# One layer of a hybrid SSD and attention decoder on 8 cores: fillings moved within the SSD step, gate sums and attention tails issued later

**Trace summary.** How to read it: one execution, slowest core, us unless ns; L and a number is a source line. 1 busy time by engine, 2 the same in 40 slices (tenths; PEclk the granted TensorE clock), 3 DMA queues, 4 the chain that set the end, 5 groups by cost and what they waited for, 6 DMA issues and landing times.

```text
span 3682.2 us, 45664 instructions; the slowest of 8 cores (3513.2 to 3682.2 us)
## 1 busy us (share of the span) xinstructions
PE 2945.8 (80%) x15182; PEld 1467.6 (40%) x15182; DVE 1468.6 (40%) x2316; ACT 1167.7 (32%) x1983; POOL 875.2 (24%) x926
## 2 busy tenths in 40 slices
PE   0799038767677678767659998999999999999588
PEld 0344024333333333222225543555555555555144
DVE  3567226454555524333311105433443443443053
ACT  2454314444544323444430004311320320330631
POOL 2210212333233404443420001211221220221023
PEclk9899558999897689888859998999999999999789
DMA  9520624111111011111024432333333333323145
GB/s 176 134 57 1 199 65 76 18 28 31 23 30 29 12 29 29 24 18 23 1 47 96 103 70 52 60 69 50 63 68 51 65 63 60 58 41 52 36 79 116
DMA packets 67906, 211.76 MB, mean 58 GB/s; under 512 B 8811, under 2 KB 28139, under 8 KB 62603
## 3 DMA queue, kind: packets, MB, share of 16 engines
q0 software_dynamic: 39872, 140.61, 22.7%
q1 hardware_dynamic: 27779, 67.96, 6.3%
HBM read 338.43 MB, written 10.70 MB: 95 GB/s over the span
## 4 chain that ended last, share of the span: by engine, by line
PE 72%; ACT 9%; DVE 6%; issue 5%; DMA 5%; POOL 2%; DVEq 0%; ACTq 0%; SPq 0%; POOLq 0%
PE psum L1865 21%; PE psum L1913 11%; PE psum L949 9%; PE psum L1786 8%; PE psum L1520 6%; PE psum L380 5%; PE psum L2039 4%; DMA arena<-x_tok 3%; DMA arena<-xT 1%; PE psum L1478 1%; PE psum L1587 1%; POOL arena L1537 1%; DVE arena L997 1%; PE psum L1835 1%; PE psum L1113 1%
## 5 line engine op out<-in xcount | busy, mean ns | idle before, releaser
L1865 PE MATMUL psum<-arena 128*128 128x438 bf16 (+1 forms) x4224 | 784.8, 348 | 6.0 <-DVE arena L1842 6.0
L1865 PEld LDWEIGHTS psum<-arena 128*128 128x128 bf16 x4224 | 412.5, 98 | 377.6 <-issue 10.8
L1888 DVE SCALAR_TENSOR_TENSOR arena<-psum,arena 128x436 f32<-128x436 f32 x528 | 354.3, 671 | 432.5 <-ACT arena L1873 404.7
L1873 ACT ACTIVATE arena<-psum,arena 128x436 f32<-128x436 f32 (+1 forms) x264 | 189.4, 717 | 830.0 <-PE psum L1865 830.0
L949 PE MATMUL psum<-arena 128*128 128x439 bf16 (+1 forms) x1920 | 445.1, 396 | 8.0 <-DMA arena<-w_xbc 8.0
L1913 PE MATMUL psum<-arena 128*128 128x436 bf16 (+1 forms) x2112 | 389.0, 347 | 0.0
L1902 POOL TENSOR_TENSOR arena<-arena 128x436 bf16<-128x436 f32 x132 | 145.5, 1103 | 646.0 <-DVE arena L1888 646.0
L1786 PE MATMUL psum<-arena 128*128 128x436 bf16 x1536 | 285.8, 349 | 14.3 <-DMA arena<-w_out 14.3
L949 PEld LDWEIGHTS psum<-arena 128*128 128x128 bf16 x1920 | 207.8, 109 | 222.5 <-issue 100.1
L1913 PEld LDWEIGHTS psum<-arena 128*128 128x128 bf16 x2112 | 206.1, 98 | 182.2
L1921 DVE TENSOR_TENSOR arena<-arena,psum 128x436 f32<-128x436 f32 (+1 forms) x192 | 116.7, 608 | 265.3 <-PE psum L1913 265.3
(11 more groups left out here) (209 smaller groups left out, 3271.1 us busy)
## 6 DMA issues: line engine op xcount, KB each, us to landing
arena<-w_up POOLq DMA_DIRECT2D x88, 512.0 KB, 7.0
arena<-w_xbc POOLq DMA_DIRECT2D x44, 512.0 KB, 7.7
arena<-w_down POOLq DMA_DIRECT2D x64, 352.0 KB, 4.5
arena<-xT SPq DMA_DIRECT2D x96, 218.0 KB, 4.0
arena<-x_tok SPq DMA_DIRECT2D x18, 1024.0 KB, 7.1
arena<-w_out POOLq DMA_DIRECT2D x16, 1024.0 KB, 8.9
out<-arena SPq DMA_DIRECT2D x16, 653.0 KB, 7.6
arena<-w_z POOLq DMA_DIRECT2D x16, 512.0 KB, 5.3
```

The source lines that it names most:

```text
L1865: i_ = pe.h.matmul(out=bank(n % 6)[:, 0:w + 2], lhsT=wup[F % NWU][:, k, :], rhs=xg2[:, k, o:o + w + 2], start=k == 0, stop=k == 15)
L1873: ac.h.activation(out=accF[n % 6][:, 0:w], in_=bank(n % 6)[:, 2:2 + w], func=AF.Identity, scale=fw[:, fblk, 2:3], bias=fb[:, fblk:fblk + 1 ...
L1888: ve.h.scalar_tensor_tensor(out=accF[n % 6][:, 0:w], in0=bank(n % 6)[:, 1 - j:1 - j + w], scalar=fw[:, fblk, 1 - j:2 - j], in1=accF[n % 6] ...
```

**Starting point.**

- profiled execution, slowest core: 3686.32 us
- span of core 1, the slowest: 3682.2 us
- spans of cores 0, 2, 3, 4, 5, 6, 7: 3667.2, 3599.7, 3588.1, 3628.5, 3617.7, 3513.2, 3523.8 us
- TensorE busy, core 1: 2945.8 us, 80%
- VectorE, ScalarE, GpSimd busy: 1468.6, 1167.7, 875.2 us
- chain that ended last: PE 72%, ACT 9%, DVE 6%, issue 5%, DMA 5%, POOL 2%

**Task.**

```python
def reference(x, p, positions, ...):          # x (1, 8192, 2048) f32
    proj = rmsnorm(h) @ w_in                  # z, xBC, dt, q, k, v
    z, xbc, dt_raw, q, k, v = split(proj)
    xbc = silu(causal_dwconv(xbc, conv_w, conv_b))            # 4 taps
    # SSD: 32 heads of 64 in 4 groups, state 128, in chunks
    y = ssd(xs, softplus(dt_raw + dt_bias), -exp(a_log), B, C) + d_skip * xs
    y = y * silu(z)                                           # gate
    y_ssm = rmsnorm(y per group of 512)                       # needs sums of y*y
    qh, kh = rope(rmsnorm(q per head)), rope(rmsnorm(k per head))
    y_att = sliding_window_attention(qh, kh, v, sinks)        # window 128, 32 heads, 8 kv
    h = h + concat(y_ssm, y_att) @ w_out
    h = h + (silu(g) * u) @ w_down            # [g|u] = dwconv3(rmsnorm(h) @ w_up)
    return h + sigmoid(rmsnorm(h) @ w_pg) * rmsnorm(p @ w_pe)
```

**Change tried.** In `beats`, for tiles of 4 chunks, the transposes' part takes 2 of 6 x fillings (behind sets 2 and 6) instead of 4, and one filling goes behind the masks of each chunk as long as more than 4 are left; in the steps of the last group, which have only z fillings, they go behind chunks 0 and 2. In `pe_ssd` up to two of the gate's sums are kept pending, and the ones left at the end of a step are issued behind sets 1 and 2 of the next. In the attention's list of events the tail becomes an event of its own, which comes behind the next unit; only ahead of the first score of a head group it is flushed. Before, each score flushed it. All engines read the same list (the edit of `act_att` is like that of `pe_att`).

```diff
--- before.py
+++ after.py
@@ -1234,12 +1234,12 @@
         fx = [f for f in fills[st] if f[0] == "x"]
         fz = [f for f in fills[st] if f[0] == "z"]
         out = {}
-        for b in (1, 3, 5, 7):
+        for b in (2, 6, 4)[:len(fx) - CPT] if CPT == 4 else (1, 4, 7):
             if fx:
                 out["t", b] = [fx.pop(0)]
         rest = fx + fz
-        for c in (1, CPT - 1):
-            if len(rest) > 2:
+        for c in range(CPT):
+            if len(rest) > 4 or (len(rest) > 2 and not fx and c % 2 == 0 and len(fx) == 0 and st >= 3 * NT):
                 out["e", c] = [rest.pop(0)]
         k, n = 2 * CPT, len(rest)
         for j in range(k):
@@ -1251,6 +1251,7 @@
                 for f in beats(st).get(key, [])] == fills[st]
 
     def pe_ssd():
+        pend = []
         for f in fills[-1]:
             pe_fill(f)
         for st in range(NST):
@@ -1260,13 +1261,15 @@
                     pe_tok(st, b)
                 elif st:
                     pe_yT(st - 1, b - 5)
+                if pend and b:
+                    pe_gn(pend.pop(0))
                 for f in bt.get(("t", b), []):
                     pe_fill(f)
             for c in range(CPT):
                 pe_cbseg(st, c)
                 for f in bt.get(("e", c), []):
                     pe_fill(f)
-            pend = [f for c in range(CPT) for f in bt.get(("e", c), []) if f[0] == "z"]
+            pend += [f for c in range(CPT) for f in bt.get(("e", c), []) if f[0] == "z"]
             for c in range(CPT):
                 for half in range(2):
                     if half:
@@ -1278,10 +1281,10 @@
                         pe_fill(f)
                         if f[0] == "z":
                             pend.append(f)
-                    while len(pend) > 1:
+                    while len(pend) > 2:
                         pe_gn(pend.pop(0))
-            for f in pend:
-                pe_gn(f)
+        while pend:
+            pe_gn(pend.pop(0))
         for i in range(4):
             pe_yT(NST - 1, i)
         for f in fills[NST]:
@@ -1650,16 +1653,32 @@
 
     def att_events():
 
-        ev = [("u", 0, u) for u in range(NU)]
+        ev, late = [], []
+
+        def unit_event(m, u):
+            ev.append(("u", m, u))
+            tail()
+            late.append((m, u))
+
+        def tail():
+            while late:
+                ev.append(("tl", *late.pop(0)))
+
+        for u in range(NU):
+            unit_event(0, u)
         held = None
         for m in range(4):
             for c in range(NQ):
-                us = [("u", m + 1, u) for u in ucut(c)] if m < 3 else []
+                us = list(ucut(c)) if m < 3 else []
                 h = (len(us) + 1) // 2
+                if c == 0:
+                    tail()
                 ev.append(("s0", m, c))
-                ev += us[:h]
+                for u in us[:h]:
+                    unit_event(m + 1, u)
                 ev.append(("s1", m, c))
-                ev += us[h:]
+                for u in us[h:]:
+                    unit_event(m + 1, u)
                 if held:
                     ev.append(("o", *held))
                 held = (m, c)
@@ -1687,50 +1706,33 @@
 
     def pe_att():
         pe_vproj()
-        late = None
         for kind, m, x in EV:
             if kind == "u":
                 pe_unit(m, x)
-                if late:
-                    pe_tail(*late)
-                late = (m, x)
-            elif kind[0] == "s":
-                if late:
-                    pe_tail(*late)
-                    late = None
+            elif kind == "tl":
+                pe_tail(m, x)
+            elif kind == "o":
+                pe_av(m, x)
+            else:
                 pe_score(m, x, int(kind[1]))
-            else:
-                pe_av(m, x)
 
...
     def dve_att():
-        late = None
         for kind, m, x in EV:
-            if kind == "u":
-                if late:
-                    dve_tail(*late)
-                late = (m, x)
-            elif kind[0] == "s":
-                if late:
-                    dve_tail(*late)
-                    late = None
-            else:
+            if kind == "tl":
+                dve_tail(m, x)
+            elif kind == "o":
                 dve_rowsum(m, x)
                 dve_out(m, x)
```

More of the change, by code:

```diff
@@ L1710, in act_att @@
                 act_unit(m, x)
-                if late:
-                    act_tail(*late)
-                late = (m, x)
-            elif kind[0] == "s":
-                if late:
-                    act_tail(*late)
-                    late = None
+            elif kind == "tl":
+                act_tail(m, x)
+            elif kind == "o":
+                act_row(m, x)
+            else:
                 act_score(m, x, int(kind[1]))
-            else:
-                act_row(m, x)
     def dve_att():
-        late = None
         for kind, m, x in EV:
-            if kind == "u":
-                if late:
-                    dve_tail(*late)
-                late = (m, x)
-            elif kind[0] == "s":
-                if late:
-                    dve_tail(*late)
-                    late = None
-            else:
+            if kind == "tl":
+                dve_tail(m, x)
+            elif kind == "o":
                 dve_rowsum(m, x)
```

**Predicted.** TensorE was taken to bound both stretches through short waits between its blocks; 80 + 45 + 53 - 20 = 158 us, less 35, plus 10, left about 133 us for core 1: 3555 us forecast, range 3500 to 3625 us.

**After the run.** The kernel now needs 2.5% less time.

| | before | after |
|---|---|---|
| time, lowest and profiled | 3678.11 and 3686.32 us | 3587.66 and 3589.81 us |
| ratio to before | | 0.9754, 95% interval 0.9726 to 0.9782 |
| spans of the profiled execution, cores 0 to 7 | as shown above | 3585.8, 3578.6, 3481.1, 3467.5, 3541.8, 3562.1, 3446.5, 3457.4 us |

The account below looks back on a forecast made before the run.

Parts of the forecast that it names:

- the attention's tails: Attention: with the next unit ahead of each tail, TensorE's 46 waits for GpSimd's squares fall to 4; about 80 us gained.
- the gate sums: SSD steps: two pending sums put a filling and a transposition before 45 waits of 59.7 us for ScalarE's squares; 45 us gained.
- masks: SSD steps 1 to 8: a filling at each chunk covers 16 of 24 waits for the exponentials; 53 us gained.
- transposes: SSD steps: fillings taken from between the transposes bring back 2 to 3 us per step; 20 us lost in all.
- the clock: TensorE's granted clock may rise from 0.84 with fewer gaps; 10 us gained.
- the 35 us taken off: Allowance for gains returning as other waits, since ScalarE and GpSimd make exponentials, masks and states; 35 us lost.
- The rival named in the prediction: ScalarE's queue paces SSD steps; covered waits reappear at y and states, attention's 80 us less a third stays: 3630 us; chance 0.12.

**Why the prediction came out in its range, and which step failed.**

The kernel was forecast at 3555 us, from a sum of 80 us for the attention's tails, 45 us for the gate sums, 53 us for masks less 20 us for transposes, less 35 us and plus 10 us for the clock. It takes about 3589 us, 2.46% less than before (0.9754), inside the range of 3500 to 3625 us. Measured one by one the terms are 95 us for the tails, 39 us for the gate sums and 43 us lost by moving the fillings, 91 us together where 133 were forecast. The masks' and transposes' term had the wrong sign, 43 us lost for 33 us gained; that the total stayed in its range is in part luck, since a tails' term 15 us too small and the 35 us taken off made up for much of it.

The main cause of the gain is the attention's tails. With them alone changed the kernel took 3586.2 us instead of 3681.3 us, 95 us less, and with the whole change 3589 us; the attention of core 1 took 428.1 us in both, 520.2 us before. A tail's two matmuls had waited for GpSimd's squares 46 times, 91.5 us; put behind the next unit they wait 4 times, 4.4 us. That step was right in its mechanism, and near in its size: 80 us forecast, 87 us of waits gone. Two effects around it were nearly in balance. TensorE now waits at the scores 74.6 us instead of 47.3, for ScalarE's exponentials and for the last tail of a head group. Against that, the same 1460 matmuls are busy 290 instead of 324 us at a granted clock of 0.92 instead of 0.85. The prediction allowed 10 us for the clock in all; the attention alone shows 34.

The gate sums were right: their waits fell from 59.7 to 15.9 us, and with the sums and the tails late but the fillings where they had been, the kernel took 3546.7 us, 39 us less than with the tails alone (forecast: 45).

The step that failed is the masks' one: that one filling behind each chunk would cover 16 of 24 waits for the exponentials, 53 us, for 20 us of new waits at the transposes. TensorE still waited for the exponentials, 28 times and 56.9 us instead of 24 times and 80.3 us. (The transposes' wait was sized rightly: it rose from 11.7 to 34.5 us, their matmuls of both directions together.) The move of the fillings cost 43 us (3546.7 to about 3589 us). The prediction took a filling of 3 to 4 us as cover for a wait of 4 us, as if the wait would stay the same, and read from busy shares of at most half that every covered wait shortens the span. But each x filling brings work for ScalarE with it, a SiLU, between two exponentials. ScalarE needs another table for each: 101 loads of 1.28 us in the SSD steps of core 1 instead of 63. And that SiLU waits for VectorE's taps, which stand behind the mask products that need the exponentials before. So the chunk became a ring of 6.83 us, exp, products, taps, table, SiLU, table, exp, where TensorE's filling takes 3.15 us. That ScalarE's order is the cause was shown by changing it alone. With the same fillings in the same places and SiLU held back behind the masks, the kernel took 3511.3 us, 78 us less, the chunk 3.36 us, the loads 53. With SiLU left out for a Copy in the same place, so with the waits but without its tables, it took 3526.0 us, 63 us less: the tables are the larger part, though the two gains do not divide exactly, as the Copy took out more loads (36 left).

Most of the loss came out behind the masks. Against the kernel with the old places of the fillings, core 1 spent 23 us less in the transposes' parts, 12 us more in the masks' and 50 us more at y and the states. There VectorE takes y out of PSUM behind the late mask products and taps, and TensorE's wait for that rose from 12.3 to 30.3 us; how the rest of the 50 us divides is not shown. With SiLU held back the masks' parts took 193 us instead of 246 and those of y and the states 238 instead of 286.

The Trainium skill's page "ScalarE: Activation LUTs" has the rule for this, in Table sets: activation calls are to be batched by table set and not by function. The runs agree: 101 loads go with 3589 us and 53 with 3511 us. Its section What ACT_TABLE_LOAD costs gives 1283 ns for a load, as the trace has it, and a drain of about 1380 ns beside it, 2.66 us for a switch. Here the measurement decides: a load starts 0.02 us after the ACTIVATE ahead of it and the next one starts 0.01 us behind the load, and a chunk without two loads is 2.60 us shorter, 1.3 us for each.

Part of the cost went over a third engine. The later masks put VectorE's last mask products into the row of five operations of GpSimd: two products took 5.11 us instead of 0.85. With four of the five operations issued earlier the products took 1.89 us and the kernel 3557 to 3567 us, ratio 0.967 instead of 0.9754. That run also had y's operands ready earlier (TensorE's wait for them 1.9 instead of 19.1 us), so the share of the hold-up alone is open.

The page "SBUF — State Buffer", Who interferes with whom, of the Trainium skill states that a VectorE instruction with two inputs in SBUF contends with a GpSimd instruction that reads SBUF; the products have both inputs in SBUF, and their 5.11 us beside GpSimd against 0.85 us alone agree.

The rival named in the prediction, that ScalarE's queue paces an SSD step, that covered waits turn up at y and the states and only the attention's gain stays, had the right engine and the right place: core 1's SSD steps took 722.5 us before and 721.2 after. Its time, 3630 us, was no nearer than the forecast, 41 us too high where 3555 us was 34 too low. It gave the attention too little, 80 us less a third, where 95 us came. It also let the gate sums' gain be absorbed, while that gain was real and was spent on the fillings. The 35 us taken off "as other waits" had this engine's name on it, but the ring could have been read from before: its timeline shows table loads at 934.80 and 936.68 us, on both sides of the SiLU between two chunks' exponentials.

**What to carry to other kernels.**

A wait of TensorE is covered by a filling only if the filling's own follow-up work on the other engines doesn't go into the chain that is waited for: before moving one, write down each engine's order between the two events, with table loads, and take the longest ring as the new period. When a consumer can be put behind the next independent block, it adds nothing to any queue, and here its wait could be counted as gain nearly in full (tails: 87 us of waits, 92 us of core 1's time; gate sums: 44 and 39 us). Waits that move within a step with the step's length unchanged (here 16 to 19 us of waits before and after, in steps of 61 to 62 us) suggest that a ring sets the step; change one engine's order alone to find which.

**What the runs showed of the hardware that was not expected.**

A VectorE product of 109x436 in bf16 that takes 0.39 us in the median took up to 5.68 us beside GpSimd operations; in the step shown one product took 4.81 us, from the first of five operations of about 1.0 us each until 0.25 us behind the last, so it was held up across several in a row. A change between SiLU's and the exponentials' table costs 1.28 us, with 0.01 to 0.03 us around it, when ScalarE's queue is full. An unchanged stretch is not exactly repeatable: the SSD steps of core 1 took 712.0 us with the tails alone changed and 722.5 us before, with the same waits; a difference of some 10 us between two kernels in one stretch says nothing by itself, and the 12 us of the masks' parts above rest on core 0 showing 13.
